# The last down projection by column halves and the final norm by half tiles, in a two-layer trunk with experts

## The diff under test

In every job, the last chunk's four products are ordered by column half first, so that bank 6 is complete at the first count of `mhalf_used` and bank 7 at the second. ScalarE evacuates bank 6 at the first count and waits for the second behind it. VectorE's instructions in the loop are unchanged. After the loop, ScalarE squares each half tile when its add is done, with its own sum; VectorE forms `first half / D + EPS` as a bias, so that the logarithm takes the second sum and this bias. The roots are taken and refined for each token tile by itself, the scaling is done in half tiles of 512 columns, and each half tile has its own store, issued when it is ready. The stores go from two of 512 KB to four of 256 KB.

```diff
@@ tensor, down()
-                    for i in range(2):
-                        f = slice(P * (2 * half + i), P * (2 * half + i) + P)
-                        for col in range(2):
+                    last = c == NC - 1
+                    for outer in range(2):
+                        for inner in range(2):
+                            i, col = (inner, outer) if last else (outer, inner)
+                            f = slice(P * (2 * half + i), P * (2 * half + i) + P)
...
-                                        fb == 0 and half == 0 and i == 0, fb == 6 and half == 1 and i == 1)
+                                        fb == 0 and half == 0 and i == 0, last and i == 1)
                         ins.then_inc(mhalf_used, 1)
@@ sync
-            sp.wait_ge(ev("out_ready"), 2)
-            for t in range(RT):
-                sp.dma_start(out[0, P * t:P * t + P, :], racc[:, t, :]).then_inc(ev("out_stored"), 16)
-            sp.wait_ge(ev("out_stored"), 16 * RT)
+            for i in range(2 * RT):
+                t, cols = i // 2, slice(512 * (i % 2), 512 * (i % 2) + 512)
+                sp.wait_ge(ev("out_ready"), i + 1)
+                sp.dma_start(out[0, P * t:P * t + P, cols], racc[:, t, cols]).then_inc(ev("out_stored"), 16)
+            sp.wait_ge(ev("out_stored"), 16 * 2 * RT)
@@ scalar, in the loop
-                    act.wait_ge(mhalf_used, 2 * NC * j + 2 * c + 2)
+                    act.wait_ge(mhalf_used, 2 * NC * j + 2 * c + (2 if c < NC - 1 else 1))
...
                         nc.scalar.activation(ysb[:, 0:512], bank[6][:, :], ACT.Copy, scale=slot_gate
                                              ).then_inc(ev("y_evac"), 1)
+                        act.wait_ge(mhalf_used, 2 * NC * j + 2 * NC)
@@ scalar, behind the loop
             for t in range(RT):
-                act.wait_ge(ev("final_ready"), t + 1)
-                nc.scalar.activation(htok[:, t, :], racc[:, t, :], ACT.Square, accum_out=sm(100 + t, 1)
-                                     ).then_inc(ev("final_squares"), 1)
-            token_rstd(0, RT, "final_squares", "final_rstd_first")
+                for half in range(2):
+                    cols = slice(512 * half, 512 * half + 512)
+                    act.wait_ge(ev("added"), 2 * t + half + 1)
+                    nc.scalar.activation(htok[:, t, cols], racc[:, t, cols], ACT.Square,
+                                         accum_out=sm(100 + 4 * half + t, 1)).then_inc(ev("final_squares"), 1)
+                act.wait_ge(ev("final_squares"), 2 * t + 2)
+                act.wait_ge(ev("final_half"), t + 1)
+                chain(nc.scalar.activation(sm(114 + t, 1), sm(104 + t, 1), ACT.Ln, bias=sm(106 + t, 1), scale=1.0 / D))
+                nc.scalar.activation(sm(114 + t, 1), sm(114 + t, 1), ACT.Exp, scale=-0.5
+                                     ).then_inc(ev("final_rstd_first"), 1)
@@ vector, behind the loop
-            add_scattered()
             end = Chain(dve, ev("final_steps"))
-            for t in range(RT):
-                dve.wait_ge(ev("added"), 2 * t + 2)
-                dve.sem_inc(ev("final_ready"), 1)
-            token_rstd(end, 0, RT, "final_rstd_first")
-            for t in range(RT):
-                v.scalar_tensor_tensor(racc[:, t, :], racc[:, t, :], sm(102 + t, 1), g_fin_b, ALU.mult, ALU.mult
-                                       ).then_inc(ev("out_ready"), 1)
+            def first_half_mean(t):
+                dve.wait_ge(ev("final_squares"), 2 * t + 1)
+                v.tensor_scalar(sm(106 + t, 1), sm(100 + t, 1), 1.0 / D, EPS, ALU.mult, ALU.add
+                                ).then_inc(ev("final_half"), 1)
+
+            def final_norm(t):
+                x, first, scale = sm(116 + t, 1), sm(114 + t, 1), sm(102 + t, 1)
+                dve.wait_ge(ev("final_squares"), 2 * t + 2)
+                dve.wait_ge(ev("final_half"), t + 1)
+                end(v.scalar_tensor_tensor(x, sm(104 + t, 1), 1.0 / D, sm(106 + t, 1), ALU.mult, ALU.add))
+                dve.wait_ge(ev("final_rstd_first"), t + 1)
+                end(v.tensor_tensor(x, x, first, ALU.mult))
+                end(v.tensor_tensor(x, x, first, ALU.mult))
+                end(v.tensor_scalar(x, x, -0.5, 1.5, ALU.mult, ALU.add))
+                end(v.tensor_tensor(scale, x, first, ALU.mult))
+
+            def final_scale(t):
+                for half in range(2):
+                    cols = slice(512 * half, 512 * half + 512)
+                    v.scalar_tensor_tensor(racc[:, t, cols], racc[:, t, cols], sm(102 + t, 1), g_fin_b[:, cols],
+                                           ALU.mult, ALU.mult).then_inc(ev("out_ready"), 1)
+
+            dve.wait_ge(ev("combined"), 1)
+            add_scattered(0)
+            add_scattered(1)
+            add_scattered(2)
+            first_half_mean(0)
+            add_scattered(3)
+            final_norm(0)
+            first_half_mean(1)
+            dve.wait_ge(ev("added"), 4)
+            final_scale(0)
+            final_norm(1)
+            final_scale(1)
```

More of the change, by code:

```diff
@@ L1904, in turn_lo, with add_scattered @@
                                 ).then_inc(ev("turn_split"), 1)
[L1906 to L1911, removed]
+            def add_scattered(i):
+                r = racc[:, i // 2, 512 * (i % 2):512 * (i % 2) + 512]
+                dve.wait_ge(ev("scattered"), i + 1)
+                v.tensor_tensor(r, r, bank[2 + i][:, :], ALU.add).then_inc(ev("added"), 1)
             pick, tmp = cut(attn, 2564, 3, NE), cut(attn, 2588, 3, NE)
```

## The program it belongs to

```python
def _rmsnorm(x, g):
    xf = x.astype(jnp.float32)
    y = xf * lax.rsqrt(jnp.mean(xf * xf, axis=-1, keepdims=True) + EPS)
    return (y * g.astype(jnp.float32)).astype(x.dtype)
...
def _swiglu(h, w1, w3, w2):
    return (jax.nn.silu(h @ w1) * (h @ w3)) @ w2
...
    y = jnp.zeros(h.shape, f32)
    for e in range(N_EXPERTS):
        y = y + gate[..., e:e + 1] * _swiglu(h, w1[e], w3[e], w2[e]).astype(f32)
...
        res = res + ffn
    return _rmsnorm(res, final_norm_g)[:, N_META:]
```

## Where the time went without the edit

| what | value |
|---|---|
| median of 3 runs (lowest to highest) | 1607.61 us (1604.76 to 1608.81) |
| the profiled execution's own time | 1605.31 us |
| its span | 1603.8 us |
| PE busy | 1546.9 us, 96% of the span |
| DVE busy | 1227.1 us, 77% |
| ACT busy | 973.1 us, 61% |
| chain that ended last, by engine | PE 89%, DVE 5%, ACT 2%, DMA 1% |
| PE idle before the 896 matmuls bank<-weights_hi,expert_hT_hi | 2.7 us in all |

### Profiler output for the unedited kernel

The page is one execution under the profiler, slowest core; times in us unless marked ns, Lnnn a source line. Parts: engine busy times, 40 slices in busy tenths (PEclk is TensorE's granted clock), DMA queues, the critical chain, the costliest instruction groups (busy, mean ns, idle before and its releaser), DMA issues.

```text
span 1603.8 us, 21755 instructions
## 1 busy us (share of the span) xinstructions
PE 1546.9 (96%) x7530; PEld 1249.7 (78%) x7530; DVE 1227.1 (77%) x1297; ACT 973.1 (61%) x1228; POOL 203.6 (13%) x244
## 2 busy tenths in 40 slices
PE   7999989999999988999999999999999999999997
PEld 5646779999865655888888888888888888888885
DVE  5878448645556643988988988888888888888897
ACT  1314333433311433888888888888888888888785
POOL 4455000120034401600000000000000000001100
PEclk9998799999999978999999999999999999999999
DMA  8401148954441105999999999999999999999993
GB/s 279 145 0 54 28 143 257 310 178 144 166 150 53 53 27 196 371 394 382 381 393 369 378 391 365 388 393 359 387 393 352 395 394 354 395 392 357 349 393 130
DMA packets 210602, 442.61 MB, mean 276 GB/s; under 512 B 13602, under 2 KB 40808, under 8 KB 210552
## 3 DMA queue, kind: packets, MB, share of 16 engines
q1 hardware_dynamic: 203832, 427.45, 73.6%
q0 software_dynamic: 3200, 11.56, 2.1%
q10 hardware_dynamic: 3520, 2.95, 0.7%
HBM read 426.17 MB, written 15.76 MB: 276 GB/s over the span
## 4 chain that ended last, share of the span: by engine, by line
PE 89%; DVE 5%; ACT 2%; DMA 1%; issue 1%; POOL 1%; DVEq 0%; ACTq 0%; POOLq 0%
PE bank L402 87%; PE bank L819 1%; DMA weight_ring<-in_moe_w 1%; PE bank L565 0%; PE bank L783 0%; DVE weights_lo L1834 0%; DMA late_region<-in_x 0%; PE bank L749 0%; DVE late_region L364 0%; DVE hT L1493 0%; DVE rstd L1484 0%; DVE cosT L365 0%; ACT late_region L1141 0%; ACT weights_hi L1141 0%; DVE rstd L1480 0%
## 5 line engine op out<-in xcount | busy, mean ns | idle before, releaser
L1834 DVE TENSOR_TENSOR weights_lo<-weight_ring,weights_hi 128x2048 fp32r<-128x2048 f32 x338 | 772.3, 2290 | 126.3 <-ACT weights_hi L1141 126.2
L1141 ACT ACTIVATE weights_hi<-weight_ring 128x1024 fp32r<-128x1024 f32 x676 | 712.2, 1061 | 162.1 <-PE bank L402 150.1
L402 PE MATMUL bank<-weights_hi,expert_hT_hi 128*128 128x512 f32 x896 | 353.9, 395 | 2.7 <-DVE expert_hT_lo L1897 2.1
L402 PE MATMUL bank<-weights_hi,expert_hT_lo 128*128 128x512 f32 x896 | 349.7, 390 | 0.0
L402 PE MATMUL bank<-weights_lo,expert_hT_hi 128*128 128x512 f32 x896 | 349.1, 390 | 0.0
L402 PEld LDWEIGHTS bank<-weights_hi,expert_hT_hi 128*128 128x128 f32 x896 | 168.4, 188 | 37.0 <-issue 2.3
L402 PEld LDWEIGHTS bank<-weights_hi,expert_hT_lo 128*128 128x128 f32 x896 | 168.1, 188 | 35.9
L402 PEld LDWEIGHTS bank<-weights_lo,expert_hT_hi 128*128 128x128 f32 x896 | 168.4, 188 | 33.5
L402 PE MATMUL bank<-weights_hi,expert_gT_hi 128*128 128x512 f32 x448 | 175.1, 391 | 0.0
L402 PE MATMUL bank<-weights_hi,expert_gT_lo 128*128 128x512 f32 x448 | 174.5, 389 | 0.0
L402 PE MATMUL bank<-weights_lo,expert_gT_hi 128*128 128x512 f32 x448 | 174.4, 389 | 0.0
(11 more groups left out here) (325 smaller groups left out, 1644.8 us busy)
## 6 DMA issues: line engine op xcount, KB each, us to landing
weight_ring<-in_moe_w SPq DMA_DIRECT2D x336, 1024.0 KB, 8.0
weight_ring<-in_dense_w SPq DMA_DIRECT2D x32, 1024.0 KB, 7.2
weight_ring<-in_w_in SPq DMA_DIRECT2D x8, 2048.0 KB, 13.1
weight_ring<-in_w_out SPq DMA_DIRECT2D x4, 2048.0 KB, 7.7
h_slots<-attn_temps SPq DMA_DIRECT2D x12, 514.0 KB, 9.9
attn_temps<-h_slots POOLq DMA_DIRECT2D x7, 514.0 KB, 7.4
y_slots<-hT POOLq DMA_DIRECT2D x7, 512.0 KB, 5.6
y_slots<-attn_temps SPq DMA_DIRECT2D x5, 512.0 KB, 10.4
```

The costliest lines, as they stand in the source:

```text
L402: return nc.tensor.matmul(o, lhsT, rhs, start=start, stop=stop)
L1141: return nc.scalar.activation(dst, src, ACT.Copy)
L1834: v.tensor_tensor(w_lo[:, m % SPLITS, :], mslot(m), w_hi[:, m % SPLITS, :].bitcast(F32), ALU.subtract).then_inc(ev("split_lo"), 1)
```

## Timing with the edit

Change in run time: -0.26%.

| | before | changed |
|---|---|---|
| median of 14 runs (lowest to highest) | 1608.59 us (1604.76 to 1610.15) | 1603.12 us (1601.11 to 1605.12) |
| ratio, 95% interval | | 0.9974 (0.9966 to 0.9982) |
| span of the profiled execution | 1603.8 us | 1600.5 us |
| its own time | 1605.31 us | 1601.83 us |

The changed kernel is 0.26% faster: 4.2 us by the ratio, 2.9 to 5.5 us by its interval. The two profiled spans differ by 3.3 us.

A forecast was written before the change was run, and what follows sets the result against it. TensorE was taken to bound the kernel up to the end of the job loop, with no gain inside it. Behind it, 0.7 us from arithmetic and 2.0 us from stores gave 2.7 us less: 1604.9 us, range 1602.0 to 1607.5.

The forecast's parts named there:

- TensorE bounds the kernel, and the loop gives nothing: Job loop: TensorE, busy 96% of the span, bounds the kernel to the loop's end; same matmuls, so no gain expected there.
- keeps its place behind the last split: After the last job: scatter still waits for bank 7, starts near 1589.29 us; last add still ends at 1593.72 us.
- The arithmetic behind the adds: Final squares, roots and scaling by half tiles: last scaling ends at 1598.65 us instead of 1599.36, 0.7 us less.
- The stores: Kernel end: only the last 256 KB wait for the last scaling, so the end comes at 1601.05 us, 2.0 us less.
- The strongest way to the other side: Eight job ends: ScalarE's new place delays a needed split 0.7 us each, 5.6 us; end returns 2.7 us; time 1610.5 us.
- The sum, 2.7 us: Behind the loop: 0.7 us from the arithmetic plus 2.0 us from the stores, 2.7 us of the 1603.8 us span.

## Afterwards

### Why the prediction was right on the size of the tail and short on the whole

**The main cause.** The kernel became faster behind its job loop, in two places. The two final stores of 512 KB, which stood together behind the last scaling, became four of 256 KB: the first two have moved before the last scaling ends, and only the last two move behind it. And the squares, the root and the scaling of the first token tile moved ahead of those of the second. Both are read from the traces. From the end of the last scaling to the end of the span it was 4.44 us and is 2.69 us; from the last add to the last scaling it was 5.64 us and is 4.63 us. With the two stores of 512 KB put back behind the last scaling, the first of these was 4.40 us again and the second stayed 4.63 us. From VectorE's last split (its last subtraction for a weight chunk's low part) to the end of the span the sum is 17.52 us before and 14.76 us changed.

**TensorE bounds the kernel, and the loop gives nothing: held, but for a trace of it.** With only the loop part of the change the kernel took 1607.36 us against 1607.28 us; with only the part behind the loop it took 1602.53 us, the whole gain. The traces show 118.50 us for a job with the column order and 118.54 us without it, some 0.3 us in all. In the first six intervals from one job's end to the next that is steady over all profiled kernels, but no wait was found that explains it.

**The scatter (the matmuls that put the last job's rows back in token order) keeps its place behind the last split, since bank 7 leaves last: held.** ScalarE copied out bank 6, the first half of the columns, 1.86 us ahead of VectorE's bank 7 instead of 0.50 us, and the scatter still started 3.01 us behind the start of the last split. The column order hastened the half that nothing waited for: VectorE makes a split for a job that never comes, and only behind it does it evacuate bank 7.

**The arithmetic behind the adds, forecast 0.7 us: mis-sized, 1.01 us in the trace.** The prediction had the last scaling end 4.93 us behind the last add, and it took 4.63 us. Tile 0's first root was there 0.2 us before the last add ended, so VectorE's small steps ran right behind that add, and it began to scale tile 0 0.94 us behind it instead of the counted 1.28 us. The scaling of a tile took 1.40 us instead of 1.3 us, and refining tile 1 0.1 us less than counted. The form of the path was as forecast: VectorE's own work. Tile 1's first root lay ready 0.6 us before VectorE took it up, so a faster ScalarE should give nothing here; no run tried it.

**The stores, forecast 2.0 us: mis-sized, 1.75 us in the trace.** The count had 0.8 us to start, 0.65 us to move 256 KB and 0.95 us of tail, 2.4 us in all, against 2.69 us measured. It let the last store move alone. In the trace the third store, issued 0.6 us before the last scaling ended, and the fourth move as one burst of 512 KB, which begins 0.2 us behind the last scaling and takes 1.4 us at 370 GB/s, and then 1.1 us pass to the end. If the third has the first half of that burst, an estimate, the fourth starts 0.9 us behind the last scaling and moves for 0.7 us: 0.9, 0.7 and 1.1 us in place of 0.8, 0.65 and 0.95 us. How much the third store delays the fourth was not tested by a run. The Trainium skill, in "DMA: Bandwidth & Descriptors", section "Anatomy of one DMA — SWDGE (gpsimd) path", fits a transfer on that path as 2.0 us plus bytes over 436,000 per us. By that fit, an estimate here because these stores are issued by SyncE, one of 256 KB takes 2.60 us and one of 512 KB 3.20 us. From issue to landing the traces have medians of 2.0 us for the four and 3.1 us for the two before, so the estimate is near for the larger store and 0.6 us too long for the smaller.

**The strongest way to the other side, a lost 0.7 us at each job end: did not happen.** The jobs became 0.04 us shorter, not longer.

**The time.** The sum, 2.7 us, is the 2.76 us that the traces show, because its two errors, 0.3 us too little and 0.25 us too much, cancel: that closeness is luck. Yet 1604.9 us was forecast and the median was 1603.12 us. The forecast started from a median of 1607.61 us of three runs, which over 14 runs was 1608.59 us. And the ratio says 4.2 us (2.9 to 5.5), above the 2.76 us and the 0.3 us of the loop. Of the rest, about 0.17 us lies outside the span: own time less span was 1.49 to 1.61 us in all 81 runs with two final stores whose span is on record, and 1.30 to 1.43 us in the 31 with four. What remains, some 1 us, stays open. It came back with the part behind the loop alone (ratio 0.9974) and between the two kernels that load half of each weight chunk (4.0 us), but the interval of the whole change reaches down to 2.9 us and that of the part behind the loop to 2.4 us, and no stretch of the traces shows it.

The single runs give a lead. With the old end of the kernel, 15 of 69 runs had a mean granted clock of 0.974 and spans of 1606.5 to 1608.5 us, among the longest. With the new arithmetic none of 43 had it, and one had 0.975, though the shorter end by itself raises this mean by 0.001 (an estimate: some 3 us less at the 1.2 GHz level). Without the 7 such runs among 27, the mean time of the kernel before is 1605.85 us, and the part behind the loop alone has 1603.02 us: 2.8 us, where all runs give 3.7 us. No profile was taken of a run with 0.974, so what happens in one, and whether the change or chance kept them away, isn't shown.

### What to carry to other kernels

At the very end of a kernel, count what stands behind the last arithmetic: splitting a store by pieces as they become ready lets bytes move before it, and lets the start of one piece pass under the work that is left, here 1.7 us of a 4.4 us tail. Before speeding up one of two producers that a consumer waits for together, look which comes last: here the slower one was held by an unneeded split, and the reordering hastened the other. Where the expected gain is smaller than the scatter of the runs, measure it from a fixed instruction near the end to the end of the span: that stretch agreed within 0.06 us between executions with the same code at the end, whose spans differed by up to 3.7 us.

### What the runs showed of the hardware

The spread of the runs, some 5 us, can hide a change of 3 us in a pair of profiles. One source is TensorE's clock at the start of the job loop. Windows of TensorE in the kernel before, and behind them in the one with the loop part alone (stretch, its length, busy us and count, granted clock, DMA share, GB/s):

```profile
600.00:636.00 36.00, 30.85 (x144) 0.86 0.56 204
636.00:640.00 4.00, 1.91 (x10) 1.00 0.02 5
640.00:645.00 5.00, 5.00 (x24) 1.00 0.62 232
```

```profile
600.00:636.00 36.00, 30.84 (x143) 0.86 0.56 204
636.00:640.00 4.00, 1.91 (x8) 0.81 0.03 8
640.00:645.00 5.00, 5.00 (x19) 0.81 0.70 224
```

Both kernels have the same code there, and in both TensorE waits for 2.1 us, until 638.4 or 638.5 us, for the first low part of the gathered tokens. In one it then stays at 2.4 GHz, in the other it runs part of the stretch to 645 us at 1.2 GHz (mean granted clock 0.81), and the chain's stretch of 72 matmuls took 18.19 us instead of 16.61 us. Of the seven profiled executions five had such a dip, with and without the change. Where it fell differed, and in one of them the loop began 3 us later besides: the first job ended at 757.8 us in the two without a dip and at 759.5 to 762.2 us in the five with one. The Trainium skill, in "TensorE: Matmul & The Clock Gate", section "What's actually happening", says of a kernel's start that the number of matmuls at the low clock varies between runs of one kernel. These two traces agree in the middle of a kernel, for the same code in two kernels, with 1.6 us between them.
